# Three passes over the row blocks in the pieces that begin a part of a two-layer decoder kernel

**Trace summary.** One profiled execution on the slowest core, in us unless ns is written; L12 is line 12 of the kernel. 1 busy time (PEld: TensorE's weight loads), 2 busy tenths in 40 slices (PEclk: granted clock), 3 DMA queues, 4 the chain that ended last, 5 costly groups with the idle time before them and its releaser, 6 DMA issues.

```text
span 1482.3 us, 17173 instructions
## 1 busy us (share of the span) xinstructions
PE 1425.6 (96%) x6926; PEld 1192.9 (80%) x6926; DVE 1255.1 (85%) x981; ACT 962.1 (65%) x812; POOL 32.1 (2%) x49
## 2 busy tenths in 40 slices
PE   4899999998998999999999999999999999999995
PEld 3888788787987888888888888888888888888884
DVE  6788787866688888998899899898899889889885
ACT  3565543334665677777777777767777777777773
POOL 1100000100001000000000000000000000000000
PEclk8999999999999999999999999999999999999998
DMA  9988588875676599999999999999999999999991
GB/s 345 333 276 296 187 284 300 277 258 186 209 261 213 194 354 381 373 366 373 337 359 358 377 359 373 374 331 368 371 368 359 376 363 334 362 373 370 364 377 65
DMA packets 211798, 473.79 MB, mean 320 GB/s; under 512 B 10832, under 2 KB 15096, under 8 KB 211712
## 3 DMA queue, kind: packets, MB, share of 16 engines
q1 hardware_dynamic: 205344, 468.83, 88.0%
q10 hardware_dynamic: 6368, 3.79, 0.9%
HBM read 471.54 MB, written 1.05 MB: 319 GB/s over the span
## 4 chain that ended last, share of the span: by engine, by line
PE 86%; DVE 7%; ACT 3%; issue 2%; DMA 1%; SPq 0%; POOL 0%; POOLq 0%; DVEq 0%; ACTq 0%
PE ps L1474 27%; PE ps L1476 26%; PE ps L1475 26%; DVE ada_acc L1008 3%; PE ps L1543 2%; DVE w_lo L401 1%; DMA raw<-in_w_in_dram 1%; ACT scratch L751 1%; PE ps L1804 1%; PE ps L1805 1%; PE ps L1632 1%; PE ps L1445 0%; PE ps L1791 0%; PE ps L1790 0%; ACT scratch L587 0%
## 5 line engine op out<-in xcount | busy, mean ns | idle before, releaser
L401 DVE TENSOR_TENSOR w_lo<-raw,w_hi 128x2048 fp32r<-128x2048 f32 (+1 forms) x399 | 907.1, 2280 | 122.0 <-ACT w_hi L395 119.1
L395 ACT ACTIVATE w_hi<-raw 128x2048 fp32r<-128x2048 f32 (+1 forms) x399 | 760.7, 1909 | 222.2 <-PE ps L1476 203.3
L1474 PE MATMUL ps<-w_hi,hT_hi 128*128 128x512 f32 (+1 forms) x1248 | 489.2, 392 | 17.0 <-DVE hT_lo L1081 12.8
L1476 PE MATMUL ps<-w_hi,hT_lo 128*128 128x512 f32 (+1 forms) x1248 | 485.0, 389 | 0.0
L1475 PE MATMUL ps<-w_lo,hT_hi 128*128 128x512 f32 (+1 forms) x1248 | 484.7, 388 | 0.0
L1474 PEld LDWEIGHTS ps<-w_hi,hT_hi 128*128 128x128 f32 x1248 | 236.0, 189 | 67.4 <-issue 18.1
L1476 PEld LDWEIGHTS ps<-w_hi,hT_lo 128*128 128x128 f32 x1248 | 235.8, 189 | 48.7
L1475 PEld LDWEIGHTS ps<-w_lo,hT_hi 128*128 128x128 f32 x1248 | 236.0, 189 | 46.8
L1474 PE MATMUL ps<-w_hi,actT_hi 128*128 128x512 f32 x536 | 214.2, 400 | 1.6 <-DVE w_lo L401 1.6
L1476 PE MATMUL ps<-w_hi,actT_lo 128*128 128x512 f32 x536 | 209.4, 391 | 0.0
L1475 PE MATMUL ps<-w_lo,actT_hi 128*128 128x512 f32 x536 | 209.1, 390 | 0.0
(11 more groups left out here) (192 smaller groups left out, 811.3 us busy)
## 6 DMA issues: line engine op xcount, KB each, us to landing
raw<-in_w_gate_up_exp_dram SPq DMA_DIRECT2D x224, 1024.0 KB, 7.3
raw<-in_w_down_exp_dram SPq DMA_DIRECT2D x112, 1024.0 KB, 7.3
raw<-in_w_ada_dram SPq DMA_DIRECT2D x48, 1024.0 KB, 5.7
raw<-in_w_in_dram SPq DMA_DIRECT2D x20, 1024.0 KB, 6.3
raw<-in_w_gate_up_dense_dram SPq DMA_DIRECT2D x20, 1024.0 KB, 6.3
raw<-in_w_down_dense_dram SPq DMA_DIRECT2D x11, 1024.0 KB, 4.9
raw<-in_w_out_dram SPq DMA_DIRECT2D x8, 1024.0 KB, 5.3
raw<-in_w_gate_up_dense_dram SPq DMA_DIRECT2D x4, 512.0 KB, 3.5
```

The costliest lines, as they stand in the source:

```text
L395: act.activation(shaped(w_hi, m % STAGED, key), shaped(raw, slot, key), ACT.Copy).then_inc(hi_ready, 1)
L401: nc.vector.tensor_tensor(shaped(w_lo, m % STAGED, key), shaped(raw, n % RAW, key), shaped(w_hi, m % STAGED, key).bitcast(F32), ALU.subtra ...
L1474: mm(dst, s_hi, m_hi, start=start, stop=False, skip_group_check=True)
L1476: return mm(dst, s_lo, m_hi, start=False, stop=last, skip_group_check=True)
```

**Starting point.**

| what | value |
|---|---|
| time, median of 3 | 1485.39 us (1484.86 to 1487.52) |
| profiled execution | 1484.0 us, its span 1482.3 us |
| PE busy | 1425.6 us, 96% of the span |
| DVE busy | 1255.1 us, 85% |
| ACT busy | 962.1 us, 65% |
| DMA | 473.79 MB, mean 320 GB/s |
| chain that ended last | PE 86%, DVE 7%, ACT 3%, issue 2%, DMA 1% |

**Computes.**

```python
for l in range(DEPTH):
    h = rmsnorm(x, g_pre_mix[l]) * (1.0 + sc_m) + sh_m
    z = jnp.einsum('bsd,dc->bsc', h, w_in)            # q, k, v, forget gate, u, s
    ...                                               # attention and spatial gating
    y = jnp.einsum('bsm,md->bsd', merged, w_out)
    x = x + (1.0 + gt_m) * rmsnorm(y, g_post_mix[l])
    h = rmsnorm(x, g_pre_ffn[l]) * (1.0 + sc_f) + sh_f
    gu = jnp.einsum('...d,df->...f', h, w_gate_up)    # dense in layer 0, 8 experts (top 2) in layer 1
    y = jnp.einsum('...f,fd->...d', silu(gu[..., :d_ff]) * gu[..., d_ff:], w_down)
    x = x + (1.0 + gt_f) * rmsnorm(y, g_post_ffn[l])
```

**Patch.** A new function does the products of a piece in three passes over its four row blocks. The first pass waits for w_hi and, at every second row block, for hT_hi; the second for w_lo; the third for hT_lo. Both functions that multiply such a piece go through it whenever they are given `ready`; without `ready` they are as before. The number of matmuls, their shapes and their operands are unchanged.

```diff
+            def by_passes(key, blocks, ready):
+
+                m = staged_at[key]
+                hi, lo = shaped(w_hi, m % STAGED, key), shaped(w_lo, m % STAGED, key)
+                kcs = [(k, key[-1] * KC // 2 + k) for k in range(KC // 2)]
+                pe.wait_ge(hi_ready, m + 1)
+                for k, kc in kcs:
+                    if k % 2 == 0:
+                        pe.wait_ge(hT_hi_ready, ready(kc))
+                    for dst, b in blocks:
+                        mm(dst, tokens(kc, b)[0], hi[:, k, :], start=kc == 0, stop=False, skip_group_check=True)
+                pe.wait_ge(raw_used, raw_at[key] + 1)
+                for k, kc in kcs:
+                    for dst, b in blocks:
+                        mm(dst, tokens(kc, b)[0], lo[:, k, :], start=False, stop=False, skip_group_check=True)
+                for k, kc in kcs:
+                    if k % 2 == 0:
+                        pe.wait_ge(hT_lo_ready, ready(kc))
+                    for dst, b in blocks:
+                        l = mm(dst, tokens(kc, b)[1], hi[:, k, :], start=False, stop=kc == KC - 1, skip_group_check=True)
+                return l
+
             def moving_weights(key, dst_of, B, ready=None, first=0, halfway=None):
 
+                if ready is not None:
+                    by_passes(key, [(dst_of(b), first + b) for b in range(B)], ready).then_inc(used, 1)
+                    return
                 h = key[-1]
                 hi, lo = staged(pe, key)
                 for k in range(KC // 2):
...
-                    if ready is not None and k % 2 == 0:
-                        pe.wait_ge(hT_lo_ready, ready(kc))
                     for b in range(B):
...
             def block_products(key, dst, b, ready=None):
 
+                if ready is not None:
+                    return by_passes(key, [(dst, b)], ready)
                 h = key[-1]
                 hi, lo = staged(pe, key)
                 for k in range(KC // 2):
                     kc = h * KC // 2 + k
-                    if ready is not None and k % 2 == 0:
-                        pe.wait_ge(hT_lo_ready, ready(kc))
```

**Effect.** The kernel needs nearly the same time, 0.22% less.

The changed kernel takes 1484.24 us (median of 20 runs, 1480.01 to 1487.69) against 1487.10 us for the kernel before (20 runs, 1483.62 to 1490.31). The ratio is 0.9978, 95% interval 0.9969 to 0.9988: 3.3 us faster, between 1.8 and 4.6. Gains in us are worked out here from such ratios; the distance of two medians (2.9 us here) can differ from them by about 1 us. The forecast was 5.0 us less than before.

What follows compares the result with a forecast made beforehand. TensorE was taken to bound the kernel where most time is spent; 1485.4 us, less 5 for six entries, less 1 for w_lo, plus 1 lost where VectorE carries the chain, gave 1480.4 us, range 1476.5 to 1485.5.

Steps and rivals of the forecast that it cites:

- mechanism of the entries: At entries before the expert stage, a piece starts when hT_hi is there, one DVE subtraction earlier; 0.86 us comes free.
- six entries behind the first: Entries of parts ahead of the expert stage, without the very first: 0.6 to 1.0 us gained each, about 5 us.
- 1 us for places where VectorE carries the chain: Behind the entries, where VectorE, not TensorE, carries the chain: some 1 us of the gain is lost.
- The 1 us for w_lo: Waits for w_lo, 3.5 us over three: at most 0.9 us (a hi pass) at perhaps one or two, so 1 us.
- nothing from the expert stage: From 510 to 1450 us TensorE is busy throughout; reordering sixteen of 336 gate pieces there was expected to gain nothing.
- The way to slower that was named: Second row-block pair needs hT_hi after two or four products; an entry loses up to 1 us, four make 1489 us.

**Why the prediction was partly right and too large.**

**The main cause of the measured outcome.** The kernel got 3.3 us (1.8 to 4.6) faster because the first pass over a piece may run before two things that VectorE makes are ready: the token remainder hT_lo and the weight remainder w_lo. With the passes kept and both waits put back in front of them, the time was that of the kernel before (ratio 0.9995, 0.9986 to 1.0004), so the order of the products gains nothing measurable by itself. With only the wait for hT_lo put back, 2.8 us of gain stayed (1.2 to 4.6); with only the wait for w_lo put back, 0.3 us (-1.0 to 1.6). By these times the early start ahead of w_lo is the larger part, but the intervals overlap. The profiles (one each, read by stretches between fixed starts of ScalarE instructions) say why the early start on hT_hi shows so little: both kernels that have it gain 0.8 us at the first expert and 0.3 us at layer 1's output projection, and both lose 0.7 to 0.9 us at the entry of layer 1 (70.26 and 70.40 us from layer 1's entry to its softmax), while the kernels that still wait for hT_lo there lose nothing (69.52 and 69.54 us). In the dense part it takes both: 0.05 us less with the wait for w_lo put back, 0.51 with that for hT_lo put back, 0.95 with neither. Passes in the experts' pieces alone gave 2.4 us (0.9 to 3.9), so most of the gain can be had there, 0.95 us of it at the very end, which is told below.

**Right: direction and mechanism of the entries.** The forecast was that the product of an entry (the place where a part begins) starts one VectorE subtraction (0.7 to 0.9 us) earlier. It does, by 0.7 us at four of the six, by 1.2 us at layer 0's output projection and 1.6 us at layer 1's, and the time fell. At the first expert the stretch got 0.83 us shorter; TensorE has no wait for VectorE close behind it there.

**Wrong, the step that failed: six entries behind the first "give 0.6 to 1.0 us each, about 5 us".** Three of them kept something: 0.95 us at the dense part (together with w_lo), 0.28 us at layer 1's output projection, 0.83 us at the first expert. The entry of layer 1 lost 0.72 us. That makes 1.3 us, where the forecast had 5 in all (5 for the entries, 1 for w_lo, 1 off). For the two entries of layer 0's mixer no gain could be told from the noise (the dense part begins at 150.4 and 150.9 us with passes ahead of it, at 150.7 to 151.5 us without). The forecast took off 1 us for places where VectorE carries the chain; that term was too small. The 1 us for w_lo was 0.51 us in the dense part, taken by itself. TensorE, started earlier, waits longer for the next thing VectorE makes. At layer 1's output projection the first product came 3.27 us behind ScalarE's start (L611, 443.10 us) in the kernel before:

```profile
446.37 0.47 PE L1474 MATMUL ps<-w_hi,hT_hi 128*128 128x512 f32 x1 [1.61 <-DVE hT_lo L1081]
```

In the changed kernel it comes 1.65 us behind that start (442.55 us), 1.62 us earlier. Then TensorE stands 0.45 us for the second pair's hT_hi and 0.16 us for the next piece's w_lo. That next piece begins only 0.55 us earlier than before, and 0.28 us is left at the end of the stretch:

```profile
444.20 1.16 PE L1491 MATMUL ps<-w_hi,hT_hi 128*128 128x512 f32 x4
...
445.82 1.19 PE L1491 MATMUL ps<-w_hi,hT_hi 128*128 128x512 f32 x4 [0.45 <-ACT hT_hi L620]
...
450.81 0.50 PE L1474 MATMUL ps<-w_hi,hT_hi 128*128 128x512 f32 x1 [0.16 <-DVE w_lo L401]
```

Two more subtractions (0.7 us each) ahead of every hT_lo before the experts, in both kernels, showed the same from the other side: the passes hid nearly all waits for hT_lo, yet their lead stayed at 3 to 4 us, with 14.5 us of waits for w_lo where the kernel without passes had 3.7 us.

**Not foreseen: the clock, a term that the forecast put at nothing.** At the entry of layer 1 the passes finish the first token block earlier, and TensorE then waits 3.9 us instead of 3.2 us for the second block's rows. Its granted clock had fallen to 0.50 of full, the lower of its levels, 1.2 GHz, before the work came back at 361.48 us (windows of PE: busy us and instructions, PEclk, DMA share, GB/s):

```profile
359.00:360.00 1.00, 0.00 (x0) 0.78 0.00 0
360.00:361.00 1.00, 0.00 (x0) 0.50 0.02 2
361.00:362.00 1.00, 0.52 (x3) 0.50 0.90 129
```

360 to 364 us ran at 0.50 where the kernel before had 0.98. The stretch became 0.72 us longer. Twelve filling products in that gap kept the clock at 1.00 and made the stretch 2.2 us shorter; the gain over the kernel before was then 6.0 us (4.0 to 8.0). The same filler in the kernel before brought 1.5 us (0 to 2.8).

The Trainium skill, "TensorE: Matmul & The Clock Gate", Part 1, states that 512-column products start 426.7 ns apart at the lower clock and that the number of products that run at it differs between runs of one kernel. The traces agree: 0.43 us between starts at the lower clock in the kernel before at 364 to 366 us, and, in code without passes there, a routing stretch of 20.1 us in two profiles with some 7 us at 0.50 and of 22.4 us in a third with some 14 us at 0.50.

**Not foreseen, and luck for the number: the end.** Behind the last expert TensorE waits 2.42 us and then scatters the rows in eight products. In the four profiles without passes in the experts, or with both waits put back, the clock fell during them; in the six others it held. Windows of PE before:

```profile
1464.00:1466.00 2.00, 0.12 (x1) 1.00 0.00 0
1466.00:1468.00 2.00, 2.00 (x6) 0.58 0.04 8
```

and after:

```profile
1462.00:1464.00 2.00, 0.20 (x1) 1.00 0.00 0
1464.00:1466.00 2.00, 1.89 (x8) 1.00 0.04 8
```

The stretch behind the last expert took 10.80 us against 11.76, and 11.42 and 12.03 in two others of the four: 0.6 to 1.2 us, about a third of the gain at most. No term of the forecast stands for it, and without it the gain would lie further below the forecast. The four had 970.1 us or more from the first expert's hT_hi to the last expert's end, the six 969.8 us or less. Whether the clock's fall hangs on that length was not tried; the cause stays open, as does how much of the w_lo part is this.

**Not refuted: "nothing from the expert stage".** The forecast took a TensorE busy in all of 940 us to mean that nothing is to be had there. The seven later experts took 849.41 us before and 849.10 after, but the profiles overlap: 848.74 to 849.37 us with passes there, 849.03 to 850.40 us without them or with both waits put back. A gain there isn't shown.

**The way to slower that was named** (the second pair's hT_hi is needed after a few products already) exists, 0.45 us at layer 1's output projection. It seems to cost nothing there, since TensorE waits for w_lo of the next piece right behind it; this is read from the rows and was not tried.

**What to carry to other kernels.**

When a wait is taken off the front of a piece, look for the next thing that the same producer makes: where TensorE waits for that too, only work that needs neither (here the rounded by rounded pass) brings time, and putting off one wait alone may bring nothing (0.05 us in the dense part). A gap that an earlier start lengthens can cost more in granted clock than the start gained; look at PEclk behind each gap, and try filling it. For effects below 0.3%, compare stretches between landmarks in several profiles, not spans.

**What the runs showed of the hardware.**

- Behind a gap of TensorE of 3.9 us at the entry of layer 1 some 4.9 us of work ran at a clock of 0.50 (361.5 to 366.4 us); behind a gap of 3.2 us it was 3.4 us (363.8 to 367.2 us). The ends are estimates from PEclk in windows of 1 us (0.81 from 366 to 367 us in the changed kernel; 0.91 from 363 to 364 and 0.89 from 367 to 368 us in the kernel before). The 1.5 us more at half speed cost some 0.75 us, which is the stretch's loss of 0.72. Twelve filling products, 2.9 us of the gap, kept the clock at 1.00.
- The same code ran the routing block in 20.1 or in 22.4 us from one profile to another, as the clock stood at 0.50 for some 7 or some 14 us of it: 2.3 us, most of what the change is worth.
